# Low halves of the down weights: subtracted by GpSimd instead of VectorE

## The chip, the core and the metric

One core of a Trainium2 chip runs the whole program. The metric is the time of one execution in device microseconds, as the median of several runs. The core has five engines that run side by side and meet at semaphores: TensorE (PE) multiplies matrices, VectorE (DVE) and ScalarE (ACT) work element by element, GpSimd (POOL) can do the same and issues the indirect transfers, and SyncE (SP) issues the other DMAs here.

## The reference

The program is one block of a streaming encoder: layer norm, an input projection, two groups of attention heads, an output projection, layer norm, a mixture of experts, layer norm. What matters here is the mixture of experts. Each of the 2048 tokens picks a group and in it two of eight experts, 32 experts in all; the rows are sorted by expert into blocks of 128, and for each block

```python
def expert_block(args):
    xb, e = args
    hid = jax.nn.silu(xb @ w_e_gate[e]) * (xb @ w_e_up[e])
    return hid @ w_e_down[e]
```

is computed, where xb is 128x1024, the gate and up weights are 1024x512 each, and the down weights 512x1024. The results, times the gate of the row, are added to the tokens' rows. All of it is float32.

## The kernel before, in words

The kernel runs in phases; the edit lies in `phase_experts` (from line 2176), which handles the blocks of 128 rows one after the other. In this execution there are 46 of them. To keep float32's precision, each operand is split into a high half, which is the operand rounded to TensorE's float32 format, and a low half, which is the operand minus the high half. Each product is three matmuls: high by high, high by low, low by high. So the weights of every block are split each time, even when the block has the same expert as the one before:

- ScalarE writes the high halves: `w_hi`, 8 pieces (k = 0 to 7) of 128x1024 that hold gate and up side by side (line 2354), and `d_hi`, 4 pieces of 128x1024 of the down weights (line 2362).
- VectorE writes the low halves, raw minus high, one instruction per piece: `w_lo` (line 2425) and `d_lo` (line 2431, in `dn_lows`). Both operands of these lie in SBUF. It also makes the low halves of x (line 2436) and of the hidden tile (line 2447), and the hidden product (lines 2440 and 2443); each of these reads one operand from PSUM.
- TensorE runs `gate_up(b)` (48 matmuls, lines 2479 to 2481), turns the next block's x (line 2501), runs `down(b - 1)` (24 matmuls, lines 2492 to 2494) and turns the hidden tile of block b (line 2508). So the down product of a block runs beside the preparation of the next block.
- SP fetches the raw weights into single buffers, with `cond=fresh`: only when the expert changes. `fetch_down(b)` waits until all four `d_lo` of the block before are done, since they read `d_raw`, and `fetch_gate_up(b + 2)` comes behind it on the same queue, in four parts that each wait for two `w_lo`.
- GpSimd issues the indirect gather of the x rows (line 2309) and the indirect scatter of the results (line 2319). Ahead of each it runs a helper, `touch`: an addition of one element with itself (line 2302) that carries a semaphore.

Each engine works its instructions off in the order of the code. In `body(b)` VectorE's order is: index of a later gather, `hidden_low(b - 1)`, `dn_lows(b - 1)`, two small copies in `pick_code`, `gu_lows(b + 1)` for k = 0 to 5, the hidden product of block b, `x_low(b + 1)`, `gu_lows(b + 1)` for k = 6 and 7. ScalarE's is: output of block b - 2, `hidden_high(b - 1)`, `dn_highs(b - 1)`, `gu_highs(b + 1)` for k = 0 to 5, the sigmoid, `x_high(b + 1)`, the last two `gu_highs`. GpSimd's is: `gather(b + 2)`, `scatter(b - 2)`.

Of the kernel before, what the change touches and what calls it, by code (L numbers as in the profile page):

```python
# [12 lines left out]
ALU = mybir.AluOpType  # L13
ACT = mybir.ActivationFunctionType
AX = mybir.AxisListType
F32 = mybir.dt.float32
# [1891 lines left out]
DT = D_EXPERT // P  # L1908
# [267 lines left out]
def phase_experts(nc, sems, ident, t, route, fetch):  # L2176
# [8 lines left out]
    with ExitStack() as ctx:  # L2185
        m = Space(nc, ctx, "moe", sems)
        w_raw, d_raw = fetch["w_raw"], fetch["d_raw"]
        w_hi = m.sb("w_hi", [P, KT, 2 * D_EXPERT], F32R)
        w_lo = m.sb("w_lo", [P, KT, 2 * D_EXPERT], F32R)
        d_hi = m.sb("d_hi", [P, DT, D], F32R)  # L2190
        d_lo = m.sb("d_lo", [P, DT, D], F32R)
# [22 lines left out]
        dn_high = m.sem("dn_high")  # L2214
        dn_split = m.sem("dn_split")
# [38 lines left out]
        def is_block(b, number):  # L2254
            return isinstance(b, int) and b == number
# [7 lines left out]
        @block.sync  # L2263
        def _(sp):
            def look_up(b):

                return (sp.value_load(route["expert"][0:1, bass.ds(b, 1)], min_val=0, max_val=N_EXPERTS - 1),
                        sp.value_load(route["fresh"][0:1, bass.ds(b, 1)], min_val=0, max_val=1))

            def fetch_gate_up(b):  # L2270
                expert, fresh = look_up(b)
                for part in range(4):
                    ks = slice(part * KT // 4, (part + 1) * KT // 4)

                    wait(sp, gu_split, KT * (b - 1) + KT // 4 * (part + 1))
                    for j, name in enumerate(("w_e_gate", "w_e_up")):
                        src = t[name][0, bass.ds(expert, 1)].squeeze(0).rearrange("(k p) n -> p k n", p=P)
                        sp.dma_start(w_raw[:, ks, j], src[:, ks], cond=fresh).then_inc(gu_in[part], 16)

            def fetch_down(b):  # L2280
                expert, fresh = look_up(b)
                wait(sp, dn_split, DT * b)
                for half in range(2):
                    ks = slice(half * DT // 2, (half + 1) * DT // 2)
                    src = t["w_e_down"][0, bass.ds(expert, 1)].squeeze(0).rearrange("(k p) n -> p k n", p=P)
                    sp.dma_start(d_raw[:, ks], src[:, ks], cond=fresh).then_inc(dn_in[half], 16)

            fetch_gate_up(1)

            def body(b, slot, use):  # L2290
                if not is_block(b, 0):
                    fetch_down(b)
                fetch_gate_up(b + 2)

            block_pairs(sp, body)

        @block.gpsimd
        def _(pool):
            def touch(which, sem, count):

                wait(pool, sem, count)
                nc.gpsimd.tensor_tensor(tick[:, which:which + 1], still[:], still[:], ALU.add).then_inc(sem, 1)

            def gather(b, slot, use):

                pool.wait_ge(indexed, b + 1)
                wait(pool, x_turned, b - 1)
                touch(0, gathering, b)
                pool.indirect_dma_start(out=x[:, slot], out_offset=None, in_=t["h1"],
                                        in_offset=bass.IndirectOffsetOnAxis(ap=index[slot][:], axis=0),  # L2310
                                        bounds_check=SEQ - 1, oob_is_err=False).then_inc(x_in[slot], 16)

            def scatter(b, slot, use):

                pool.wait_ge(coded, b + 1)
                pool.wait_ge(y_copied, b + 1)
                wait(pool, y_stored[1 - slot], 16 * (use + slot))
                touch(1, scattering, b)
                pool.indirect_dma_start(out=t["acc"], in_=y[:, slot], in_offset=None,
                                        out_offset=bass.IndirectOffsetOnAxis(ap=code[slot][:], axis=0),  # L2320
                                        bounds_check=SEQ + P - 1, oob_is_err=True, compute_op=ALU.add
                                        ).then_inc(y_stored[slot], 16)

            nc.gpsimd.memset(still[:], 0.0).then_inc(cleared, 1)
            nc.gpsimd.memset(x[:, 0], 0.0).then_inc(cleared, 1)
            pool.wait_ge(cleared, 2)
            gather(0, 0, 0)
            nc.gpsimd.memset(x[:, 1], 0.0).then_inc(cleared, 1)
            pool.wait_ge(cleared, 3)
            gather(1, 1, 0)  # L2330

            def body(b, slot, use):
                gather(b + 2, slot, use + 1)
                if not (is_block(b, 0) or is_block(b, 1)):
                    scatter(b - 2, slot, use - 1)

            pairs = block_pairs(pool, body)
            scatter(2 * pairs - 2, 0, pairs - 1)
            scatter(2 * pairs - 1, 1, pairs - 1)
            for i in range(2):  # L2340
                pool.wait_ge(x_in[i], 16 * (pairs + 1))
                for part in (2 * i, 2 * i + 1):
                    pool.wait_ge(gu_in[part], 32 * (2 * pairs + 2))
                pool.wait_ge(dn_in[i], 16 * (2 * pairs))
                pool.wait_ge(y_stored[i], 16 * pairs)
# [60 lines left out]
        @block.vector  # L2406
        def _(dve):
            def pick_index(b, slot, use):

                wait(dve, x_in[slot], 16 * use)  # L2410
                nc.vector.tensor_scalar(index[slot][:], route["tokens"][:, bass.ds(b, 1)], 0.0, None,
                                        ALU.add).then_inc(indexed, 1)

            def pick_code(b, slot, use):

                wait(dve, y_stored[slot], 16 * use)
                nc.vector.tensor_scalar(gate[slot][:], route["gates"][:, bass.ds(b, 1)], 0.0, None,
                                        ALU.add).then_inc(gated, 1)
                nc.vector.tensor_scalar(code[slot][:], route["codes"][:, bass.ds(b, 1)], 0.0, None,
                                        ALU.add).then_inc(coded, 1)  # L2420

            def gu_lows(b, ks):
                for k in ks:
                    dve.wait_ge(gu_high, KT * b + k + 1)
                    nc.vector.tensor_tensor(w_lo[:, k], w_raw[:, k].rearrange("p j n -> p (j n)"),  # L2425
                                            w_hi[:, k].bitcast(F32), ALU.subtract).then_inc(gu_split, 1)

            def dn_lows(b):
                for k in range(DT):
                    dve.wait_ge(dn_high, DT * b + k + 1)  # L2430
                    nc.vector.tensor_tensor(d_lo[:, k], d_raw[:, k], d_hi[:, k].bitcast(F32),  # L2431
                                            ALU.subtract).then_inc(dn_split, 1)

            def x_low(b, slot):
                dve.wait_ge(xT_high, b + 1)
                nc.vector.tensor_tensor(xT_lo[:, slot], ps_x[:], xT_hi[:, slot].bitcast(F32), ALU.subtract).then_inc(xT_split, 1)  # L2436

            def swish(b):
                dve.wait_ge(sigmoid, b + 1)
                nc.vector.tensor_tensor(act_g[:], ps_gu[:, 0], sig[:], ALU.mult).then_inc(silu, 1)  # L2440
                dve.wait_ge(silu, b + 1)
                wait(dve, h_turned, b)
                nc.vector.tensor_tensor(hid[:], act_g[:], ps_gu[:, 1], ALU.mult).then_inc(hidden, 1)

            def hidden_low(b):
                dve.wait_ge(hT_high, b + 1)
                nc.vector.tensor_tensor(hT_lo[:], ps_h[:], hT_hi[:].bitcast(F32), ALU.subtract).then_inc(hT_split, 1)

            def body(b, slot, use):
                pick_index(b + 2, slot, use + 1)  # L2450
                if not is_block(b, 0):
                    hidden_low(b - 1)
                    dn_lows(b - 1)
                    pick_code(*before(b, slot, use))
                gu_lows(b + 1, range(0, EARLY))
                swish(b)
                x_low(b + 1, 1 - slot)
                gu_lows(b + 1, range(EARLY, KT))

            pick_index(0, 0, 0)  # L2460
            pick_index(1, 1, 0)
            gu_lows(0, range(0, 4))
            x_low(0, 0)
            gu_lows(0, range(4, KT))
            pairs = block_pairs(dve, body)
            pick_code(2 * pairs - 1, 1, pairs - 1)
            hidden_low(2 * pairs - 1)
            dn_lows(2 * pairs - 1)

        @block.tensor  # L2470
        def _(pe):
# [217 lines left out]
```

## Time and profile before

| | us |
|---|---|
| three runs, median (lowest to highest) | 2470.27 (2469.62 to 2470.92) |
| the profiled execution | 2470.16 |
| its span, first to last instruction | 2468.5 |
| TensorE busy | 2192.7 (89%) |
| VectorE busy | 1709.2 (69%) |
| ScalarE busy | 1489.7 (60%) |
| GpSimd busy | 324.4 (13%) |
| mean granted TensorE clock | 0.947 |

The profile is of one execution. Busy time counts instructions that compute or move; a timeline's row has the start in us from the start of the span, the duration in us, the engine, the line of the code, the operation and its tiles, how many of a kind followed one another, and in square brackets the idle time before it with what ended it. The experts' phase runs from about 1545 to 2411 us of the span. The granted clock is a share of TensorE's full speed: 1.00 is 2.4 GHz and 0.50 is 1.2 GHz.

### The profile page before, as it was taken

Reading aid. Unit: us, or ns where it says so; the run is one execution under the profiler, and the core shown is the slowest. Engines: PE = TensorE matmul, PEld = TensorE weight load, DVE = VectorE, ACT = ScalarE, POOL = GpSimd, SP = SyncE. Lnnn points to the kernel's source line nnn. Section 1 sums busy time; section 2 is a strip of 40 time slices with the busy share of each in tenths; the row PEclk is TensorE's granted clock in tenths of the full one; section 3 lists DMA queues with packets and bytes.
Section 4 is the critical chain, followed back from the end, with each engine's and each line's share of the span. In section 5 each row is a group of like instructions: output and inputs, shape, how many; then the busy total and the mean of one; then the engine's idle time right before and its main releaser. Section 6 shows DMA issues by size and latency. Waiting matters only on the chain. (4 is left out here: it accounts for less than half of the span.)

```text
span 2468.5 us, 35853 instructions
## 1 busy us (share of the span) xinstructions
PE 2192.7 (89%) x11294; PEld 1786.4 (72%) x11294; DVE 1709.2 (69%) x3150; ACT 1489.7 (60%) x2262; POOL 324.4 (13%) x429
## 2 busy tenths in 40 slices
PE   6999999678699989999899993799999999999970
PEld 5788888555477777777778872687888888788860
DVE  5323231288588887888643336898999999899976
ACT  4323241176577676777643330777888888788856
POOL 0112111100000000000000000222222222222211
PEclk9999999889899999999999995899999999999985
DMA  6536252533341222222043323897887969999837
GB/s 197 177 107 198 102 183 81 152 79 96 109 116 32 53 67 66 62 69 75 20 139 136 137 110 136 298 376 242 275 291 214 302 203 363 321 296 304 270 73 289
DMA packets 220553, 420.61 MB, mean 170 GB/s; under 512 B 47912, under 2 KB 97144, under 8 KB 219288
## 3 DMA queue, kind: packets, MB, share of 16 engines
q1 hardware_dynamic: 187760, 316.08, 37.9%
q0 software_dynamic: 31648, 101.89, 14.3%
q10 hardware_dynamic: 1040, 1.31, 0.2%
q8 instruction: 57, 0.93, 0.2%
q14 instruction: 48, 0.39, 0.1%
HBM read 437.68 MB, written 86.39 MB: 212 GB/s over the span
## 5 line engine op out<-in xcount | busy, mean ns | idle before, releaser
L2425 DVE TENSOR_TENSOR moe_w_lo<-fetch_w_raw,moe_w_hi 128x1024 fp32r<-128x1024 f32 x376 | 435.5, 1218 | 14.3 <-ACT moe_w_hi L2354 14.0
L2354 ACT ACTIVATE moe_w_hi<-fetch_w_raw 128x1024 fp32r<-128x1024 f32 x376 | 369.1, 1053 | 70.8 <-PEq L96 32.4
L2479 PE MATMUL moe_ps_gu<-moe_w_hi,moe_xT_hi 128*128 128x512 f32 x736 | 293.8, 399 | 4.3 <-DVE moe_xT_lo L2436 4.2
L2481 PE MATMUL moe_ps_gu<-moe_w_hi,moe_xT_lo 128*128 128x512 f32 x736 | 289.3, 393 | 0.0
L2480 PE MATMUL moe_ps_gu<-moe_w_lo,moe_xT_hi 128*128 128x512 f32 x736 | 289.0, 393 | 0.0
L1434 ACT ACTIVATE fox_p_hi<-fox_ps_t 128x512 fp32r<-128x512 f32 (+4 forms) x352 | 181.0, 530 | 108.7 <-PE fox_ps_t L1574 107.7
L1501 DVE TENSOR_TENSOR fox_p_lo<-fox_ps_t,fox_p_hi 128x512 fp32r<-128x512 f32 (+4 forms) x352 | 211.0, 611 | 28.9 <-ACT fox_p_hi L1434 28.1
L1574 PE MATMUL fox_ps_t<-ident,fox_s 128*128 128x128 f32 (+1 forms) x1216 | 199.8, 279 | 29.6 <-ACT fox_s L1427 18.8
L2431 DVE TENSOR_TENSOR moe_d_lo<-fetch_d_raw,moe_d_hi 128x1024 fp32r<-128x1024 f32 x184 | 213.1, 1221 | 10.5 <-ACT moe_d_hi L2362 7.2
L1488 DVE CUSTOM_DVE_ANT_0 fox_s<-fox_ps_r,fox_ncum 128x512 f32<-128x512 f32 (+4 forms) x352 | 193.6, 569 | 20.8 <-PE fox_ps_r L1559 13.5
L1427 ACT ACTIVATE fox_s<-fox_s,fox_ntop 128x144 f32<-128x144 f32 (+5 forms) x192 | 173.3, 904 | 48.0 <-DVE fox_ntop L1496 47.6
L1574 PEld LDWEIGHTS fox_ps_t<-ident,fox_s 128*128 128x128 f32 (+1 forms) x1216 | 141.1, 137 | 75.7 <-ACT fox_s L1427 27.4
L509 ACT ACTIVATE proj_qk_out<-proj_ps_chunk 128x512 f32<-128x512 f32 x52 | 31.1, 598 | 261.6 <-PE proj_ps_chunk L742 261.6
L2362 ACT ACTIVATE moe_d_hi<-fetch_d_raw 128x1024 fp32r<-128x1024 f32 x184 | 179.6, 1059 | 0.4 <-issue 0.4
L599 DVE TENSOR_TENSOR proj_w_lo<-ahead_raw,proj_w_hi 128x2048 fp32r<-128x2048 f32 (+1 forms) x28 | 59.9, 2140 | 160.3 <-ACT proj_w_hi L501 160.3
L740 PE MATMUL proj_ps_chunk<-proj_hT_hi,proj_w_hi 128*128 128x512 f32 x416 | 163.4, 393 | 1.4 <-ACT proj_qk_out L509 1.0
L2479 PEld LDWEIGHTS moe_ps_gu<-moe_w_hi,moe_xT_hi 128*128 128x128 f32 x736 | 139.7, 190 | 33.9 <-DVE moe_xT_lo L2436 3.5
L1558 PE MATMUL fox_ps_r<-fox_k_hi,fox_q_two 128*128 128x512 f32 (+4 forms) x352 | 140.1, 398 | 26.6 <-DVE fox_mx L1488 12.8
L1585 PE MATMUL fox_ps_o<-fox_p_hi,fox_v_two 128*128 128x512 f32 (+4 forms) x352 | 160.9, 457 | 1.9 <-issue 1.7
L742 PE MATMUL proj_ps_chunk<-proj_hT_hi,proj_w_lo 128*128 128x512 f32 x416 | 162.0, 390 | 0.0
L741 PE MATMUL proj_ps_chunk<-proj_hT_lo,proj_w_hi 128*128 128x512 f32 x416 | 161.9, 389 | 0.0
L2481 PEld LDWEIGHTS moe_ps_gu<-moe_w_hi,moe_xT_lo 128*128 128x128 f32 x736 | 139.6, 190 | 30.3
(319 smaller groups left out, 4978.8 us busy)
## 6 DMA issues: line engine op xcount, KB each, us to landing
fetch_w_raw<-in_w_e_gate_dram SPq DMA_DIRECT2D x192, 512.0 KB
fetch_w_raw<-in_w_e_up_dram SPq DMA_DIRECT2D x192, 512.0 KB
fetch_d_raw<-in_w_e_down_dram SPq DMA_DIRECT2D x92, 1024.0 KB
ahead_raw<-in_w_in_dram SPq DMA_DIRECT2D x24, 1024.0 KB, 5.2
gates_wide<-in_x_dram SPq DMA_DIRECT2D x16, 512.0 KB
h<-gates_wide POOLq DMA_DIRECT2D x16, 512.0 KB, 3.3
gates_wide<-qT SPq DMA_DIRECT2D x32, 256.0 KB, 4.1
mix_h<-h SPq DMA_DIRECT2D x16, 512.0 KB, 3.7
```

Of the source, the lines that this page charges most:

```text
L1427: nc.scalar.activation(here, here, ACT.Exp, bias=ntop[:, n % 2, j:j + 1], accum_out=part[g][:, j, c:c + 1]).then_inc(probs, 1)
L1434: nc.scalar.activation(p_hi[0:keys, k % P_SLOTS, skip:SBT], ps_t[k % T_BANKS][0:keys, skip:SBT], ACT.Copy).then_inc(p_high, 1)
L1488: nc.vector.tensor_tensor_reduce(out=s[g % 2][:, at:at + width], in0=ps_r[ring_of["row", r] % R_BANKS][:, 0:width], in1=ncum[:, h % 2, key ...
L1501: nc.vector.tensor_tensor(p_lo[0:keys, k % P_SLOTS, skip:SBT], ps_t[k % T_BANKS][0:keys, skip:SBT], p_hi[0:keys, k % P_SLOTS, skip:SBT].bi ...
L1574: done = nc.tensor.transpose(out[0:keys, j * P:(j + 1) * P], s[g % 2][:, at:at + keys], ident[:])
L2354: nc.scalar.activation(w_hi[:, k], w_raw[:, k].rearrange("p j n -> p (j n)"), ACT.Copy).then_inc(gu_high, 1)
L2362: nc.scalar.activation(d_hi[:, k], d_raw[:, k], ACT.Copy).then_inc(dn_high, 1)
L2425: nc.vector.tensor_tensor(w_lo[:, k], w_raw[:, k].rearrange("p j n -> p (j n)"), w_hi[:, k].bitcast(F32), ALU.subtract).then_inc(gu_split, 1)
L2431: nc.vector.tensor_tensor(d_lo[:, k], d_raw[:, k], d_hi[:, k].bitcast(F32), ALU.subtract).then_inc(dn_split, 1)
L2479: nc.tensor.matmul(out, xT_hi[:, slot, k], w_hi[:, k, cols], start=k == 0, stop=False)
L2480: nc.tensor.matmul(out, xT_hi[:, slot, k], w_lo[:, k, cols], start=False, stop=False)
L2481: done = nc.tensor.matmul(out, xT_lo[:, slot, k], w_hi[:, k, cols], start=False, stop=k == KT - 1)
```

## The change

`dn_lows`, the four subtractions that make `d_lo`, moves from VectorE's program to GpSimd's. In GpSimd's body it stands first, ahead of the gather and the scatter; behind the loop it stands between the last two scatters. The operands, the shapes, the semaphores `dn_high` and `dn_split` and everything on the other engines stay as they are.

```diff
@@ GpSimd
+            def dn_lows(b):
+                for k in range(DT):
+                    pool.wait_ge(dn_high, DT * b + k + 1)
+                    nc.gpsimd.tensor_tensor(d_lo[:, k], d_raw[:, k], d_hi[:, k].bitcast(F32),
+                                            ALU.subtract).then_inc(dn_split, 1)
+
             def body(b, slot, use):
+                if not is_block(b, 0):
+                    dn_lows(b - 1)
                 gather(b + 2, slot, use + 1)
                 if not (is_block(b, 0) or is_block(b, 1)):
                     scatter(b - 2, slot, use - 1)
 
             pairs = block_pairs(pool, body)
             scatter(2 * pairs - 2, 0, pairs - 1)
+            dn_lows(2 * pairs - 1)
             scatter(2 * pairs - 1, 1, pairs - 1)
@@ VectorE
-            def dn_lows(b):
-                for k in range(DT):
-                    dve.wait_ge(dn_high, DT * b + k + 1)
-                    nc.vector.tensor_tensor(d_lo[:, k], d_raw[:, k], d_hi[:, k].bitcast(F32),
-                                            ALU.subtract).then_inc(dn_split, 1)
-
                 if not is_block(b, 0):
                     hidden_low(b - 1)
-                    dn_lows(b - 1)
                     pick_code(*before(b, slot, use))
@@
             pick_code(2 * pairs - 1, 1, pairs - 1)
             hidden_low(2 * pairs - 1)
-            dn_lows(2 * pairs - 1)
```

## Rows read from the trace of the kernel before

**Rows 1.** The page, busy time (us), share of the span and instructions per engine.
```profile
PE 2192.7 (89%) x11294; PEld 1786.4 (72%) x11294; DVE 1709.2 (69%) x3150; ACT 1489.7 (60%) x2262; POOL 324.4 (13%) x429
```
**Rows 2.** Busy time of each engine by stretch, granted clock, DMA share, GB/s.
```profile
core 0: us, PE busy (x) PEld busy (x) DVE busy (x) ACT busy (x) POOL busy (x), PEclk, DMA share, GB/s
1600.00:1700.00 100.00, 95.23 (x439) 78.03 (x438) 90.24 (x101) 75.89 (x84) 21.68 (x20) 0.97 0.96 340
...
1900.00:2000.00 100.00, 100.00 (x474) 83.02 (x473) 95.72 (x109) 84.28 (x92) 25.60 (x24) 1.00 0.79 249
```
**Rows 3.** Waits, 1565 to 2410 us: total us, times, longest us.
```profile
ACT moe_w_hi L2354 <- DMA fetch_w_raw<-in_w_e_up_dram: 31.5, 26, 4.3
...
PE moe_ps_h L2508 <- DVE moe_hid L2443: 6.9, 4, 3.1
...
PE moe_ps_y L2492 <- DVE moe_d_lo L2431: 3.9, 1, 3.9
...
PE moe_ps_gu L2479 <- DVE moe_xT_lo L2436: 1.8, 4, 0.6
```
**Rows 4.** Timeline of TensorE, one block: hidden transposes, first down matmul, next transposes.
```profile
1899.81 0.60 PE L2508 MATMUL moe_ps_h<-ident,moe_hid 128*128 128x128 f32 x4
...
1911.97 0.47 PE L2492 MATMUL moe_ps_y<-moe_d_hi,moe_hT_hi 128*128 128x512 f32 x1
...
1917.54 0.60 PE L2508 MATMUL moe_ps_h<-ident,moe_hid 128*128 128x128 f32 x4
```
**Rows 5.** The hidden transposes alone: min/median/max ns, first and last start.
```profile
L2508 PE MATMUL moe_ps_h<-ident,moe_hid x184: 270/272/473, 1571.4 to 2383.5; 128*128 128x128 f32 x184
```
**Rows 6.** Timeline of VectorE, the same block.
```profile
1902.59 4.63 DVE L2431 TENSOR_TENSOR moe_d_lo<-fetch_d_raw,moe_d_hi 128x1024 fp32r<-128x1024 f32 x4 [0.26 <-ACT moe_d_hi L2362]
...
1907.26 6.89 DVE L2425 TENSOR_TENSOR moe_w_lo<-fetch_w_raw,moe_w_hi 128x1024 fp32r<-128x1024 f32 x6
...
1914.79 0.69 DVE L2443 TENSOR_TENSOR moe_hid<-moe_act_g,moe_ps_gu 128x512 f32<-128x512 f32 x1
1915.40 1.22 DVE L2436 TENSOR_TENSOR moe_xT_lo<-moe_ps_x,moe_xT_hi 128x1024 fp32r<-128x1024 f32 x1
1916.53 2.35 DVE L2425 TENSOR_TENSOR moe_w_lo<-fetch_w_raw,moe_w_hi 128x1024 fp32r<-128x1024 f32 x2
```
**Rows 7.** Timeline, GpSimd and TensorE, the end of the last block.
```profile
2385.93 1.54 POOL L2319 DMA_INDIRECT acc<-moe_y,moe_code  x1 [0.57 <-issue]
...
2387.60 0.80 PE L2492 MATMUL moe_ps_y<-moe_d_hi,moe_hT_hi 128*128 128x512 f32 x1 [3.88 <-DVE moe_d_lo L2431]
```
**Rows 8.** Groups by line, GpSimd: busy us, mean ns, idle us before.
```profile
L2325 POOL MEMSET moe_x<- 128x1024 f32 x1 | 0.9, 947 | 0.0
...
L2324 POOL MEMSET moe_still<- 1x1 f32 x1 | 0.1, 88 | 45.9 <-POOLq L96 45.9
```
**Rows 9.** Timeline, GpSimd's helper alone and beside VectorE's subtractions.
```profile
1667.10 0.22 POOL L2302 TENSOR_TENSOR moe_tick<-moe_still 1x1 f32<-1x1 f32 x1
...
1901.44 0.18 POOL L2302 TENSOR_TENSOR moe_tick<-moe_still 1x1 f32<-1x1 f32 x1 [12.64 <-DVE moe_index L2411]
...
1903.25 0.61 POOL L2302 TENSOR_TENSOR moe_tick<-moe_still 1x1 f32<-1x1 f32 x1
...
1665.97 4.74 DVE L2431 TENSOR_TENSOR moe_d_lo<-fetch_d_raw,moe_d_hi 128x1024 fp32r<-128x1024 f32 x4 [0.26 <-ACT moe_d_hi L2362]
```
**Rows 10.** Timeline of ScalarE, the block of rows 4.
```profile
1901.02 0.59 ACT L2377 ACTIVATE moe_hT_hi<-moe_ps_h 128x512 fp32r<-128x512 f32 x1
1901.49 3.90 ACT L2362 ACTIVATE moe_d_hi<-fetch_d_raw 128x1024 fp32r<-128x1024 f32 x4
1905.29 5.79 ACT L2354 ACTIVATE moe_w_hi<-fetch_w_raw 128x1024 fp32r<-128x1024 f32 x6
```
**Rows 11.** Stretch behind an idle time of TensorE, columns as in rows 2.
```profile
1685.00:1690.00 5.00, 4.94 (x12) 3.89 (x13) 5.00 (x6) 5.00 (x7) 2.07 (x3) 0.50 0.03 11
```
**Rows 12.** Timeline of TensorE, the hidden transposes ahead of that stretch.
```profile
1683.85 1.11 PE L2508 MATMUL moe_ps_h<-ident,moe_hid 128*128 128x128 f32 x4 [3.14 <-DVE moe_hid L2443]
```
**Rows 13.** Timeline of SP's queue, the block of rows 4: the down weights.
```profile
1907.51 1.05 SPq L2286 DMA_DIRECT2D fetch_d_raw<-in_w_e_down_dram  x2
```

## What the change was expected to do

> **What bounds the kernel now.** I read the page first: TensorE is busy 89% of the span, VectorE 69%, ScalarE 60%, GpSimd 13% [rows 1]. The edit lies in one stage alone, so I then read stretches of 100 us in that stage. From 1900 to 2000 us TensorE is busy all of the time at full granted clock, and VectorE 95.7%; from 1600 to 1700 us, where every block brings a new expert, the DMA engines are busy 96% and TensorE falls to 95.2% [rows 2]. The list of waits says how little TensorE loses once the stage has started: 6.9 us behind the hidden product, 1.8 behind the low half of x, 3.9 behind the low half of a down weight, 12.6 together [rows 3]. So the stage is bound by TensorE, with VectorE only a little behind it.
>
> One block's period is 1917.54 - 1899.81 = 17.73 us, from one transpose of the hidden tile to the next [rows 4]. Over the stage, from the first of these transposes to the last, there are 46 of them (184 instructions of 4) in 2383.5 - 1571.4 = 812 us: 45 periods of 18.04 us on average [rows 5]; the 0.3 above the block shown is mostly late weights.
>
> **What is removed.** Four subtractions per block leave VectorE: 4.63 us in the block shown [rows 6], out of a period that it fills almost without a gap. This alone buys at most the 12.6 us of waits, and less: ScalarE waits 31.5 us for late gate and up weights ahead of the same hidden product [rows 3], which the edit doesn't mend, and the 3.9 us are the last block's [rows 7]. So the gain is bounded by 0.5% and I take it as about zero.
>
> **What is added.** GpSimd runs the same four subtractions, 128x1024 with two SBUF inputs. No row of before shows that. Its price p is bounded by GpSimd's own rows: a fill of 128x1024 takes 947 ns, one of 1x1 88 ns, so 0.84 ns per column for one pass [rows 8]; the 1x1 addition of line 2302 takes 0.18 us where nothing holds it, which serves as the fixed part [rows 9]. Two reads, one after the other, with the write hidden: 0.18 + 2 x 0.84 = 1.9 us. Two reads and a write, nothing hidden: 0.18 + 3 x 0.84 = 2.7 us. VectorE's own 1.22 us (2.35 for two that overlap a little, 4.63 for four) [rows 6] is below both, but the fill shows that even one pass takes 0.95 here. I take the middle, 2.3 us, an estimate. The Trainium skill, GPSIMD Engine Reference, section 3.1, times a two-input fp32 instruction of 2048 columns at 4497 ns on GpSimd and 2293 on VectorE; half of the first is 2.25 us, and by it the sum below would come to about 2622 us.
>
> Taken alone, 4 x 2.3 = 9.2 us would be hidden: the first subtraction can start some 2 to 3 us into the block, and TensorE asks for the last down weight only after 16 us. The question is what VectorE does meanwhile.
>
> **Do the two engines hold each other up?** The trace before answers it with the small helper on line 2302, a 1x1 GpSimd addition with SBUF inputs that runs twice per block. With VectorE idle it takes 0.18 us. At 1903.25 it takes 0.61 us, until 1903.86; VectorE had begun a subtraction with two SBUF inputs at 1902.59, which at 1.22 us ends at 1903.81 [rows 6, 9]. The timeline has 44 helpers that met a VectorE subtraction (those of more than 0.18 us), and 43 of them ended 0.04 to 0.06 us after the end of a VectorE instruction, whether they had waited 0.04 us or 0.9. So GpSimd waits for the whole instruction and gets its turn at the boundary, even when VectorE has the next one ready. In the other direction there is one row: at 1667.10 the helper arrives just at a boundary, and VectorE's four subtractions take 4.74 instead of 4.63 us, 0.11 more [rows 9]. So VectorE waits too; whether for all of a long GpSimd instruction, the trace can't show. From below the cost of this is the 0.11 us, from above all of p for each w_lo that meets one. I take the upper end, since in the shown direction the wait is for the whole instruction.
>
> The Trainium skill, SBUF — State Buffer, section "Who interferes with whom", states that a VectorE instruction with two SBUF inputs contends with a GpSimd instruction that reads SBUF, and that the second to issue blocks until the first has finished. The 43 helpers agree for GpSimd waiting; for VectorE waiting only the 0.11 us does.
>
> **The new block.** Time 0 is the end of the hidden product on VectorE, when that is what TensorE waits for. The transpose takes 0.60, ScalarE's hT_hi reaches the d_hi instructions 0.47 after its start, and the first d_hi takes 1.05 (3.90 for four that start 0.95 apart): with 0.1 for two handovers it is out at 2.25 us. The first w_hi of the next block is out at 6.05, behind the four d_hi [rows 4, 10]. VectorE meanwhile does xT_lo and the last two w_lo of the block before, 1.22 + 2.35 less overlaps, to 3.4 us [rows 6]. Then:
> - GpSimd 3.45 to 5.75 and 5.8 to 8.1 (two subtractions, VectorE having only hT_lo and the small copies to do);
> - the first w_lo, ready at 6.1, waits 2 us; then VectorE and GpSimd alternate: w_lo to 9.4, third subtraction to 11.7, w_lo to 13.0, fourth to 15.3;
> - four w_lo in a row, 4.62 us, to 20.0; the two steps of the hidden product, 1.33 us, to 21.3.
> As a formula: 3.45 + 2 x 1.22 + 4.62 + 1.33 + 5 x 0.05 + 4p = 12.1 + 4p. If GpSimd always went first, or VectorE did, the same instructions would still be strung on one line and the sum changes by at most 1 us.
>
> TensorE in the same time: transposes, gate/up and the turning of x to 12.2, down to 17.7 [rows 4]. It then idles until 21.3, so it is no longer the bound. An idle time like that costs clock: after 3.14 us without work the granted clock fell to half (1.2 GHz) and the transpose took 1.11 instead of 0.60 us [rows 4, 11, 12]. Five us and more at half speed also eat at least 2.5 us of TensorE's slack in that block, so the next one idles less; I put 0.25 us per block on the path, half of the 0.5.
>
> **What queues behind the new waits.** GpSimd's gather and scatter now stand behind four waits and subtractions, and start after 15 us instead of 2. The gathered rows are wanted by TensorE 12 us into the next block, 33 us after time 0: covered. On SP the next down weights wait for the fourth low half, at 15.3 instead of 7.7 us [rows 4, 13], and the gate and up weights are queued behind them. ScalarE wants them at 22.4 and 26.2 us. At the 340 GB/s of 1600 to 1700 us [rows 2] 2 MB take 6.2 us and the next 1 MB 3.1, so they land at about 21.5 and 24.6, later where the scatter competes; a w_hi that is 2 us late is still hidden, as its w_lo waits for GpSimd. I cost this at nothing; without that cover it is 1 to 2 us for each block with a new expert. It also means that the 0.3 us of DMA trouble disappears under the longer block.
>
> **The end of the stage.** For the last block GpSimd issues a scatter first, to 2387.5, and TensorE had begun down at 2387.60 after the first low half [rows 7]. The four subtractions then pace or precede down at half clock: about 3 us more.
>
> **Sum.** 45 x (12.1 + 9.2 + 0.25 - 18.04) = 45 x 3.51 = 158, plus 3: 161 us. The profiled execution took 2470.16 us (span 2468.5), the median of the three runs is 2470.27, so 2631 us. With p = 1.9 the block is 19.8 us (TensorE idles too little for the clock to matter much): +79 + 3, 2552 us. With p = 2.7 it is 23.4 (0.5 for the clock in each): +241 + 3, 2714 us.
>
> **Rivals.**
> - *VectorE isn't held.* GpSimd waits for VectorE, but VectorE loses only some 0.1 us each time, as in the one row. Its chain is then 6.1 + 6.89 + 1.33 = 14.3 us against TensorE's 17.7, so TensorE stays the bound and the time is 2470, give or take the 12.6 us of waits and the later weight loads. It decides as soon as the holds are under 3.4 us per block, which is also p under 1.4 with full holds. For it: the only hold that the trace shows is 0.11 us. Against it: the helper was then nearly done. Chance 0.11: 0.07 within 0.2%, 0.04 faster.
> - *Held, but for a part of each instruction* (1 to 1.6 us instead of 2.3): 2480 to 2550 us. No row speaks for sharing; 43 helpers speak against it. Chance 0.08.
> - *GpSimd slower than 2.7 us, or late weights on top.* At p = 3.2 the block is 24.9 + 0.5, +331 us: about 2800. Nothing in the trace bounds p from above but my three passes, and a block with late weights could add its 1 to 2 us. Chance 0.09.
> - *The forecast*, both wait for whole instructions and p between 1.9 and 2.7: 2552 to 2714 us. Chance 0.72.
>
> **How the numbers follow.** The forecast's own range, 2552 to 2714 with its two prices, holds 0.72. To hold the time 8 times in 10 I take in all of the partial hold, from 2480 us: 0.80 for 2480 to 2715, which leaves out the first rival and the third. About 0.2% (5 us) is what a measurement of this kernel can tell from no change. Slower 0.89, within 0.2% 0.07, faster 0.04.
>
> **What would show it.** In the changed profile: the GpSimd subtractions at 1.9 to 2.7 us when VectorE is in hT_lo, longer when they wait; idle time of some 2.3 us before the first three w_lo; the period of the hidden transposes at 20 to 23 us instead of 17.73; TensorE waiting for the hidden product in nearly every block, with granted clock at half after it; and VectorE's share of the stage falling. If the w_lo run without gaps beside the GpSimd rows, the first rival is right and I am wrong by 160 us.

## The result, and the profile after

The changed kernel takes 2595.35 us (median; 2591.19 to 2596.34) beside 2470.6 for the kernel before in the same comparison: a ratio of 1.0501, interval 1.0482 to 1.0519, or 125 us more. The forecast was 2631 us, 161 more. So the sign, the range and the main mechanism held, and the size was 36 us too large. The profiled execution is the one of 2596.34 us, its span 2594.7.

The page's busy times and two stretches of the stage, columns as in [rows 1] and [rows 2]:

```profile
PE 2240.4 (86%) x11294; PEld 1805.7 (70%) x11294; DVE 1688.4 (65%) x2966; ACT 1498.8 (58%) x2262; POOL 917.9 (35%) x613
```
```profile
1600.00:1700.00 100.00, 90.80 (x407) 72.98 (x406) 76.34 (x70) 71.18 (x78) 82.87 (x40) 0.97 1.00 347
1900.00:2000.00 100.00, 91.10 (x418) 73.91 (x417) 79.23 (x75) 72.99 (x80) 82.96 (x39) 0.98 0.71 230
```

TensorE is no longer busy throughout: 91% where it was 100%. GpSimd went from 25.6 to 83 us in 100. VectorE lost 184 instructions of some 1.14 us, 210 us of work, and its busy time fell by only 20.8 us, from 1709.2 to 1688.4. Something made the other instructions longer. The waits, from 1565 to 2520 us, answer to [rows 3]:

```profile
...
DVE moe_gate L2426 <- DMA acc<-moe_y,moe_code: 113.8, 37, 5.1
ACT moe_w_hi L2363 <- DMA fetch_w_raw<-in_w_e_up_dram: 111.6, 73, 4.3
...
PE moe_ps_h L2509 <- DVE moe_hid L2446: 59.4, 43, 2.4
...
PE moe_ps_gu L2480 <- DVE moe_xT_lo L2439: 22.1, 41, 0.6
```

TensorE now waits for the hidden product in 43 of 46 blocks instead of 4. But the list also has two larger entries which offer themselves as causes: ScalarE waits 111.6 us for late weights (31.5 before), and VectorE's small copy of the gate waits 113.8 us for scatters. The list doesn't contain the cause itself, since a wait for the other engine inside an instruction isn't idle time. It shows in durations. First the two instructions by name, minimum, median and maximum in ns; then the timeline of VectorE and GpSimd in one block (these rows answer to [rows 6] and [rows 9]):

```profile
L2335 POOL TENSOR_TENSOR moe_d_lo<-fetch_d_raw,moe_d_hi x184: 2370/3250/3454, 1577.5 to 2517.3; 128x1024 fp32r<-128x1024 f32 x184
...
L2434 DVE TENSOR_TENSOR moe_w_lo<-fetch_w_raw,moe_w_hi x376: 1208/1215/3503, 1549.1 to 2505.4; 128x1024 fp32r<-128x1024 f32 x188
```
```profile
1995.02 3.38 POOL L2335 TENSOR_TENSOR moe_d_lo<-fetch_d_raw,moe_d_hi 128x1024 fp32r<-128x1024 f32 x1
...
1996.06 3.43 DVE L2434 TENSOR_TENSOR moe_w_lo<-fetch_w_raw,moe_w_hi 128x1024 fp32r<-128x1024 f32 x1
...
1998.35 3.40 POOL L2335 TENSOR_TENSOR moe_d_lo<-fetch_d_raw,moe_d_hi 128x1024 fp32r<-128x1024 f32 x1
...
2009.74 1.22 DVE L2434 TENSOR_TENSOR moe_w_lo<-fetch_w_raw,moe_w_hi 128x1024 fp32r<-128x1024 f32 x1
2009.94 3.29 POOL L2335 TENSOR_TENSOR moe_d_lo<-fetch_d_raw,moe_d_hi 128x1024 fp32r<-128x1024 f32 x1 [2.24 <-ACT moe_d_hi L2371]
...
2010.94 0.68 DVE L2450 TENSOR_TENSOR moe_hT_lo<-moe_ps_h,moe_hT_hi 128x512 fp32r<-128x512 f32 x1
```

A w_lo that took 1.22 us takes 3.43 beside a GpSimd subtraction, and a subtraction that takes 2.37 us alone takes 3.38. They alternate, one pair each 1998.35 - 1995.02 = 3.33 us. At 2010.94 VectorE's hT_lo, which reads one operand from PSUM, takes its usual 0.68 us in the middle of a subtraction (2009.94 to 2013.23): it isn't held. In all, the 376 w_lo are busy for 622.8 us instead of 435.5, 187 us more, against the 210 that left VectorE.

The hidden transposes, to compare with [rows 5], and one of them with its wait:

```profile
L2509 PE MATMUL moe_ps_h<-ident,moe_hid x184: 270/273/476, 1574.3 to 2503.6; 128*128 128x128 f32 x184
```
```profile
2007.61 0.66 PE L2509 MATMUL moe_ps_h<-ident,moe_hid 128*128 128x128 f32 x4 [1.84 <-DVE moe_hid L2446]
```

(2503.6 - 1574.3) / 45 = 20.65 us per block instead of 18.04. That is 45 x 2.61 = 117 us; 3 more lie ahead of the first transpose (1574.3 against 1571.4; over all runs, the kernel before among them, it starts between 1571 and 1576, so these 3 need not be the edit's) and 6 behind the last (2594.7 - 2503.6 = 91.1 against 85.0). Together they are the 126 us between the spans.

### The profile page after: what moved, and what is told of

It reads as the page before. It is cut to its first block and busy times, and to the rows that moved or that the text cites. A ratio compares the mean times of both kernels' runs of the same rounds, so it can differ in the third digit from the quotient of the medians.

```text
span 2594.7 us, 35832 instructions
## 1 busy us (share of the span) xinstructions
PE 2240.4 (86%) x11294; PEld 1805.7 (70%) x11294; DVE 1688.4 (65%) x2966; ACT 1498.8 (58%) x2262; POOL 917.9 (35%) x613
## 5 line engine op out<-in xcount | busy, mean ns | idle before, releaser
L2434 DVE TENSOR_TENSOR moe_w_lo<-fetch_w_raw,moe_w_hi 128x1024 fp32r<-128x1024 f32 x376 | 622.8, 1713 | 67.8 <-ACT moe_w_hi L2363 67.7
L2335 POOL TENSOR_TENSOR moe_d_lo<-fetch_d_raw,moe_d_hi 128x1024 fp32r<-128x1024 f32 x184 | 532.6, 2930 | 150.2 <-ACT moe_d_hi L2371 150.2
L2363 ACT ACTIVATE moe_w_hi<-fetch_w_raw 128x1024 fp32r<-128x1024 f32 x376 | 378.0, 1053 | 161.2 <-DMA fetch_w_raw<-in_w_e_up_dram 111.6
L2480 PE MATMUL moe_ps_gu<-moe_w_hi,moe_xT_hi 128*128 128x512 f32 x736 | 305.7, 415 | 24.7 <-DVE moe_xT_lo L2439 24.5
L2481 PE MATMUL moe_ps_gu<-moe_w_lo,moe_xT_hi 128*128 128x512 f32 x736 | 299.8, 407 | 0.0
L2482 PE MATMUL moe_ps_gu<-moe_w_hi,moe_xT_lo 128*128 128x512 f32 x736 | 299.0, 406 | 0.0
L1395 POOL DMA_DIRECT2D o<-fox_o x32 | 24.1, 752 | 540.6 <-DVE fox_o L1514 528.1
L1488 DVE CUSTOM_DVE_ANT_0 fox_s<-fox_ps_r,fox_ncum 128x512 f32<-128x512 f32 (+4 forms) x352 | 193.6, 569 | 20.8 <-PE fox_ps_r L1559 13.6
L2480 PEld LDWEIGHTS moe_ps_gu<-moe_w_hi,moe_xT_hi 128*128 128x128 f32 x736 | 146.3, 199 | 65.8 <-issue 30.6
L2482 PEld LDWEIGHTS moe_ps_gu<-moe_w_hi,moe_xT_lo 128*128 128x128 f32 x736 | 146.1, 199 | 32.4
L2481 PEld LDWEIGHTS moe_ps_gu<-moe_w_lo,moe_xT_hi 128*128 128x128 f32 x736 | 146.4, 199 | 30.1
```

The source lines that it names most:

```text
L1488: nc.vector.tensor_tensor_reduce(out=s[g % 2][:, at:at + width], in0=ps_r[ring_of["row", r] % R_BANKS][:, 0:width], in1=ncum[:, h % 2, key ...
L2335: nc.gpsimd.tensor_tensor(d_lo[:, k], d_raw[:, k], d_hi[:, k].bitcast(F32), ALU.subtract).then_inc(dn_split, 1)
L2363: nc.scalar.activation(w_hi[:, k], w_raw[:, k].rearrange("p j n -> p (j n)"), ACT.Copy).then_inc(gu_high, 1)
L2480: nc.tensor.matmul(out, xT_hi[:, slot, k], w_hi[:, k, cols], start=k == 0, stop=False)
L2481: nc.tensor.matmul(out, xT_hi[:, slot, k], w_lo[:, k, cols], start=False, stop=False)
L2482: done = nc.tensor.matmul(out, xT_lo[:, slot, k], w_hi[:, k, cols], start=False, stop=k == KT - 1)
```

## The experiments

The theory: both engines read SBUF in these instructions, each holds the other for a whole instruction, and VectorE's chain with its holds has become the bound. Two rivals come from the list of waits: late weights, because the fetch now waits for GpSimd's fourth subtraction; and VectorE's wait for the scatter. A third is that each subtraction on GpSimd simply costs its share.

**Weight loads cut to a few columns**, in both kernels, with all waits kept:

```diff
-sp.dma_start(d_raw[:, ks], src[:, ks], cond=fresh).then_inc(dn_in[half], 16)
+sp.dma_start(d_raw[:, ks, 0:16], src[:, ks, 0:16], cond=fresh).then_inc(dn_in[half], 16)
 ...  # and 8 columns of each gate and up load
```

> The kernel before, with every load of gate, up and down weights inside the loop cut to a few columns (so the blocks keep the first expert's weights and the results are not the experts'). All waits and queues stay. Both theories: only the late-weight blocks of before (18.5 to 21 us) go to 17.7 us: some 14 us less, about 2455 us.

> The changed kernel with the same loads cut to a few columns. Theory (VectorE is held): the block stays at 20.5 us, so 2575 to 2595 us, about 130 us above the kernel before with the same cut. Rival (later weight loads, 111.6 us of ScalarE's waits for them): the difference is gone, 2455 to 2470 us.

Measured: 2460.23 us for the kernel before, 2591.2 for the changed one (ratios to the kernel before 0.9955, 0.9938 to 0.9972, and 1.0492, 1.0475 to 1.0510). The difference between the two didn't go away, it is 131 us. The hidden transposes, first the kernel before with small loads, then the changed one:

```profile
L2508 PE MATMUL moe_ps_h<-ident,moe_hid x184: 270/272/327, 1574.6 to 2373.6; 128*128 128x128 f32 x184
```
```profile
L2509 PE MATMUL moe_ps_h<-ident,moe_hid x184: 272/273/330, 1573.1 to 2497.3; 128*128 128x128 f32 x184
```

799.0 / 45 = 17.76 and 924.2 / 45 = 20.54 us. Without a single late weight the changed block is 0.1 us shorter, and VectorE is held in every one. Late weights aren't needed for the loss, and removing them gives back 4 us, which the two intervals don't tell from nothing.

That doesn't mean that they do nothing in the changed kernel. In 20 of its 45 blocks ScalarE waits 4 us or more for gate and up weights; there the first w_lo of the six starts late, and most of them aren't held. One such block:

```profile
2038.49 9.11 DVE L2434 TENSOR_TENSOR moe_w_lo<-fetch_w_raw,moe_w_hi 128x1024 fp32r<-128x1024 f32 x6 [1.90 <-ACT moe_w_hi L2363]
```
```profile
2037.40 2.01 ACT L2363 ACTIVATE moe_w_hi<-fetch_w_raw 128x1024 fp32r<-128x1024 f32 x2 [3.71 <-DMA fetch_w_raw<-in_w_e_up_dram]
```

In these 20 blocks the holds lengthen the w_lo by 2.4 us per block on average, in the other 25 by 5.5, and yet the two kinds take nearly the same, 20.72 and 20.59 us: the two delays fill the same stretch of the block.

**Fills instead of subtractions.** GpSimd does as much work in the same place, but reads next to nothing:

```diff
-nc.gpsimd.tensor_tensor(d_lo[:, k], d_raw[:, k], d_hi[:, k].bitcast(F32), ALU.subtract).then_inc(dn_split, 1)
+touch(2, filling, 2 * (DT * b + k))
+nc.gpsimd.memset(pad[:], 0.0).then_inc(filling, 1)                       # 128x1536
+nc.gpsimd.memset(d_lo[:, k].bitcast(F32), 0.0).then_inc(dn_split, 1)     # 128x1024
```

> GpSimd's four subtractions are replaced, each by the small helper (which carries the wait) and two fills: 1536 columns of a spare tile and 1024 columns of the low half, which becomes zero, so that part of the product is left out. By the fill's rate this is 0.2 + 1.4 + 0.95 = 2.5 us per piece, as long as one subtraction alone (2.37 us), and SP, TensorE, gather and scatter wait for it as for the subtraction. But only the helper's one element is read from SBUF. Theory (VectorE is held while GpSimd reads): w_lo back at 1.2 us each but for some 0.1 us at a helper, the block at 17.7 to 18 us, 2465 to 2495 us. Rival (the longer road of the low halves: later loads, gather, scatter and semaphores; or any GpSimd work beside VectorE): within 20 us of 2595 us.

Measured: 2546.57 us (ratio 1.0303, 1.0286 to 1.0320). Neither number. The hold is gone as the theory says, shown by the first row below (w_lo by name, minimum, median, maximum ns); the fills lasted 1.38 and 0.95 us. (A fill differs from a subtraction in its operation too, and no run separates that from the reads.) Yet 77 us remain. Of the waits the scatter's is the largest, but behind it VectorE still waits for w_hi, 91 times, and ScalarE for weights:

```profile
L2437 DVE TENSOR_TENSOR moe_w_lo<-fetch_w_raw,moe_w_hi x376: 1212/1218/1228, 1550.2 to 2457.2; 128x1024 fp32r<-128x1024 f32 x188
```
```profile
...
DVE moe_gate L2429 <- DMA acc<-moe_y,moe_code: 137.2, 38, 7.2
DVE moe_w_lo L2437 <- ACT moe_w_hi L2366: 126.5, 91, 6.4
ACT moe_w_hi L2366 <- DMA fetch_w_raw<-in_w_e_up_dram: 75.7, 67, 4.0
...
ACT moe_d_hi L2374 <- DMA fetch_d_raw<-in_w_e_down_dram: 52.5, 31, 4.4
```

**Both at once**, the fills and the small loads:

> The kernel with fills in place of GpSimd's subtractions (low halves of the down weights zero, left out of the product), and with the weight loads in the loop cut to a few columns (so the blocks keep the first expert's weights). Theory (the 77 us that the fills still cost are late weights, and without SBUF reads VectorE isn't held): the block goes back to 17.7 us, 2455 to 2470 us, 120 to 135 us below the changed kernel with the same cut. Rival (GpSimd's longer road, by its semaphores and its scatter, costs by itself): stays near 2546 us.

Measured: 2463.46 us (ratio 0.9973, 0.9963 to 0.9982), and every block but the first takes 17.73 or 17.74 us. So the four runs make a table:

| | full loads | small loads |
|---|---|---|
| the kernel before | 2470 | 2460 |
| GpSimd subtracts | 2595 | 2591 |
| GpSimd fills, same length | 2547 | 2463 |

With small loads, replacing the reads gives back 128 us of 131: the hold is the whole loss there. With full loads it gives back 49, because a second delay stands close behind the first. The two don't add up: counted from the 2463 us with neither, the hold alone costs 128 us, the late weights alone 83, and both together 132.

**The late fetch alone**, in the kernel before, VectorE subtracting:

```diff
 wait(sp, dn_split, DT * b)
+if not is_block(b, 0):
+    wait(sp, gu_split, KT * (b + 1) + 6)
```

> The kernel before, VectorE subtracting, but SP's fetch of the down weights (and the gate and up weights queued behind it) also waits until six w_lo of the next block are done, so it starts at about 14 us of the block as in the changed kernel, instead of 7.7. It is the cost of the later fetch alone, with a block of 17.7 us. Theory: some 2 to 3 us on each of the blocks with a new expert, 2530 to 2570 us; hidden in the changed kernel, where the block is 20.5 us for another reason. Rival (late fetch costs nothing, so the fills cost for another reason): 2465 to 2480 us.

Measured: 2592.64 us (ratio 1.0494, 1.0476 to 1.0511), 122 us: far above my 60 to 100. In the block whose transposes start at 1990.93 the fetch is issued here, 16.4 us into it:

```profile
2007.32 1.02 SPq L2288 DMA_DIRECT2D fetch_d_raw<-in_w_e_down_dram  x2
```

It is later than in the changed kernel (2022.58, 15.0 us behind 2007.61) or with the fills (2000.70, 14.7 us behind 1985.96), and costs more. With the hold out of the way, a fetch some 7 us later than [rows 13] costs 83 us (the fills, full loads over small), and one 9 us later 122 over the kernel before, on 31 blocks with a new expert: 2.7 and 3.9 us each. Only the second of the two has the four subtractions on VectorE, so not all of the difference need be the fetch's.

**Two and one of the four on GpSimd**, the last pieces, with a semaphore of their own:

```diff
-for k in range(DT):            # GpSimd
+for k in range(DVE_DOWN, DT):
+for k in range(DVE_DOWN):      # VectorE, in its old place; DVE_DOWN is 2, then 3
```

> GpSimd makes two of the four low halves (pieces 2 and 3), VectorE the other two, with a semaphore for each. Theory: on one line VectorE ends its hidden product at 3.4 + 2 x 1.13 + 2 x 2.3 + 6.9 + 1.3 = 18.4 us, just above TensorE's 17.7, so about 45 x 0.4 plus a few us: 2475 to 2505 us. Rival (every subtraction on GpSimd costs its share): half of the 125 us, about 2533 us. Rival (late weights): their fetch is only 2 to 3 us later than before, 2475 to 2500 us, so it isn't told apart from the theory by this run alone.

> GpSimd makes only the last piece, VectorE the other three. Theory: 3.4 + 3 x 1.13 + 2.3 + 6.9 + 1.3 = 17.3 us, below TensorE's 17.7, so TensorE is the bound and the move costs nothing: 2460 to 2475 us. Rival (each subtraction costs its share): a quarter of 125 us, about 2500 us.

Measured: 2520.19 us (1.0202, 1.0187 to 1.0218) with two, 2474.88 (1.0020, 1.0011 to 1.0029) with one. So the first subtraction moved costs about 6 us (a block takes 17.8), the second 45, and the last two 75 together: not a share each, but a chain that lies hidden until it passes TensorE's 17.7 us. The run with one decides that, 2475 us where the third rival asks for 2500; two alone lies between the theory's 2505 and that rival's 2533. My estimate for two was 15 to 45 us short. The block there takes 18.9 us and VectorE's timeline has no gap in it; I had left its hT_lo and the small copies, some 0.7 us, out of that sum.

**Halves.** The subtractions cut in two, with one count of the semaphore per pair:

> The changed kernel with each subtraction of 1024 columns cut into two of 512. Theory (GpSimd's reading time and the w_lo stand on one line): each half takes about 1.25 us, the four pieces 10 us instead of 9.5, so the block is 0.4 to 0.8 us longer than 20.5: 2612 to 2635 us. Rival (the loss is the turn-taking at long GpSimd instructions, so that a w_lo which waits for a shorter one loses less): the first six w_lo are held six times for at most 1.2 us instead of three times for 2.2, but GpSimd's later pieces fall behind the hidden product: 2540 to 2590 us.

Measured: 2632.06 us (1.0658, 1.0641 to 1.0676), inside the theory's range; half a piece that isn't held takes 1.27 to 1.30 us:

```profile
L2336 POOL TENSOR_TENSOR moe_d_lo<-fetch_d_raw,moe_d_hi x368: 1267/1296/2355, 1576.7 to 2554.3; 128x512 fp32r<-128x512 f32 x184
```

But the number came about in another way, so its hit is luck. In the block from 1700.37 on the six w_lo are held by halves, and the block takes 20.64 us; in the next one no w_lo is held, and it takes 23.03:

```profile
1706.42 13.20 DVE L2436 TENSOR_TENSOR moe_w_lo<-fetch_w_raw,moe_w_hi 128x1024 fp32r<-128x1024 f32 x6 [0.48 <-ACT moe_w_hi L2365]
...
1734.91 2.36 DVE L2436 TENSOR_TENSOR moe_w_lo<-fetch_w_raw,moe_w_hi 128x1024 fp32r<-128x1024 f32 x2 [2.70 <-ACT moe_w_hi L2365]
```
```profile
1733.82 2.01 ACT L2365 ACTIVATE moe_w_hi<-fetch_w_raw 128x1024 fp32r<-128x1024 f32 x2 [3.67 <-DMA fetch_w_raw<-in_w_e_up_dram]
```
```profile
1718.83 1.04 SPq L2286 DMA_DIRECT2D fetch_d_raw<-in_w_e_down_dram  x2
```

The 17 blocks in which halves hold at least five w_lo take 20.69 us on average, hardly more than the 20.53 with whole subtractions and small loads; the other 28 take 21.85. In the block shown GpSimd's last half ends 18.2 us behind its transposes instead of 14.7, so the next fetch is issued at 18.5, and the block behind it waits for weights. Shorter holds didn't help where they met the w_lo, as there were more of them; the further 37 us stand nearly all in the other 28 blocks, and in 19 of these ScalarE waits 4 us or more for gate and up weights. A run of the halves with small loads, which would show it by itself, was not made.

**The small copies later**, behind the hidden product:

> The changed kernel with VectorE's two small copies (gate and code), which wait 113.8 us in all for the scatter, moved behind the hidden product. Theory: the first w_lo that stands behind them is held by GpSimd's second subtraction anyway, so at most 1 us per block on some blocks: 2575 to 2598 us. Rival (this new wait is what lengthens the block): most of 113.8 us comes back, about 2500 us.

Measured: 2599.22 us (1.0525, 1.0509 to 1.0542), 1 us above my range and far from the rival's 2500: nothing gained. The wait for the scatter left VectorE (1.3 us remain) and came back as ScalarE's wait for the copy, 115.7 us; TensorE's wait for the hidden product stays as it was:

```profile
ACT moe_y L2392 <- DVE moe_gate L2426: 115.7, 44, 4.5
...
PE moe_ps_h L2510 <- DVE moe_hid L2446: 62.7, 45, 2.3
...
DVE moe_gate L2426 <- DMA acc<-moe_y,moe_code: 1.3, 1, 1.3
```

**An earlier fetch**, as a try at beating both kernels: the first half of the down weights released by two low halves instead of four, in the kernel before.

> The kernel before, VectorE subtracting, with SP's fetch of the first half of the down weights released by two low halves instead of four, so 2.3 us earlier; the second half and everything behind it stay. If the 10 us that the kernel before loses to late weights hang on the start of the down weights' fetch as the late-fetch run suggests, 2460 to 2467 us, faster than both kernels. If they hang on the DMA engines' own rate in the run of new experts (96% busy there), or on the gate and up weights queued behind, 2468 to 2472 us.

Measured: 2468.29 us, ratio 0.9998, 0.9989 to 1.0007: no difference. A fetch 7 us later is expensive, a first half 2.3 us earlier is worth nothing; what the kernel before still loses to late weights doesn't hang on the start of this half. The second half and the gate and up weights behind it still waited for all four, so those are not ruled out.

## Why the prediction held, and where it missed

**The bound and the gain.** TensorE bound the stage and relieving VectorE was worth nothing: with the fills and small loads VectorE is as relieved as it can be, and the time is 2463 us, not below the 2460 of the kernel before with the same loads. This step held.

**The price p.** 2.3 us was taken; the shortest rows are 2.37. The two bounds, 1.9 and 2.7, enclose it. The Trainium skill, GPSIMD Engine Reference, section 3.1, by whose figure for 2048 columns half as many are estimated at 2.25 us, is 0.12 below.

**The hold.** I took the upper end, a whole GpSimd instruction, over the 0.11 us of the one row. The changed kernel's 3.43 us for a w_lo that takes 1.22 alone shows 2.2 us, nearly all of p, and beside GpSimd's fills, which write more and read nothing, it is gone. So the first rival, in which VectorE isn't held, falls. The Trainium skill, SBUF — State Buffer, "Who interferes with whom", has three statements that these runs bear out: the second to issue waits (3.43 and 3.38 us), a GpSimd instruction that only writes doesn't hold a VectorE instruction with two SBUF inputs (no w_lo above 1.23 us beside the fills), and a VectorE instruction with one SBUF input isn't held (hT_lo at 0.68 us).

**The sum, too large by 36 us.** The block was forecast at 12.1 + 9.2 + 0.25 = 21.55 us and took 20.65, a difference of 0.9, which is 41 us over 45 blocks. In the block from 2007.61 on it goes like this, counted from the end of the hidden product at 2007.56: the first subtraction ended at 5.7 (forecast 5.75), the fourth, which started at 2018.91 and took 3.38, at 14.7 (15.3), the next hidden product at 20.5 (21.3). Three terms were mis-sized. A pair of a w_lo and a subtraction was put at 1.22 + 2.3 + 0.1 = 3.6 us and takes 3.33, although the subtraction is 0.07 dearer: the two overlap at the change. The last four w_lo, put at 4.62 + 0.05, took 4.5. And the 0.25 us for the granted clock mostly didn't fall due: TensorE waited 1.84 us here and not 3.6, and the stretches behind it show the clock at 1.00 and not at half:

```profile
2008.00:2010.00 2.00, 1.44 (x8) 1.04 (x7) 2.00 (x3) 1.69 (x3) 0.06 (x1) 1.00 1.07 293
2010.00:2012.00 2.00, 2.00 (x11) 1.65 (x10) 1.62 (x3) 2.00 (x3) 2.00 (x1) 1.00 0.84 166
```

In the other direction, the end of the stage cost 6 us instead of 3. I had the four subtractions wait for the issue of a scatter; but that scatter first waits 5.14 us for the one before it to land, so that down starts only at 2513.22:

```profile
2508.48 0.18 POOL L2302 TENSOR_TENSOR moe_tick<-moe_still 1x1 f32<-1x1 f32 x1 [5.14 <-DMA acc<-moe_y,moe_code]
...
2513.22 0.80 PE L2493 MATMUL moe_ps_y<-moe_d_hi,moe_hT_hi 128*128 128x512 f32 x1 [9.30 <-POOL moe_d_lo L2335]
```

With the 3 us ahead of the first transposes: 161 - 41 + 3 + 3 = 126. One slip in the bounds changes nothing here: with p = 1.9 the formula gives 19.7 us and 2548, not 19.8 and 2552.

**What queues behind.** "I cost this at nothing" held in the time: 4 us between full and small loads. It held only in part for the reason given, that a late w_hi is hidden as its w_lo waits for GpSimd: in 20 of 45 blocks the w_lo wait for w_hi instead, and that those blocks come out as long as the held ones was luck. The price without the cover, 1 to 2 us for each block with a new expert, was also too small: it is 2.7 with the fills. So the first rival's time, 2470 us, was wrong too: without the hold this kernel would have taken about 2547 us, by the run with the fills, since the late weights stood ready to take over. And I didn't name the wait of VectorE's copies for the later scatter, 113.8 us in all. It is covered, as the run with the copies moved shows, but I had asked only who waits for the gather.

**How it would show.** I expected idle time before the first w_lo. It shows instead as longer instructions, on both engines, and it counts as busy: that is why VectorE's busy time fell by 20.8 us where 210 us of work had left. Half clock behind TensorE's waits, which I had listed too, doesn't show in the stretches above.

## What to carry to other kernels

Work moved to GpSimd is free only if the engine's reading time and VectorE's two-SBUF-input instructions together fit beside the bound; here 1 subtraction of 4 nearly fitted (6 us) and 4 cost 125 us. Look for such holds in the minimum and maximum durations, not in idle times or lists of waits, and test them with an equally long instruction that reads nothing. And before calling a delay covered, price it without the cover: here a second delay of 83 us stood behind the first, and removing either alone gave back 49 or 4 us.

## What the runs showed of the hardware that I had not expected

A GpSimd subtraction and a w_lo that hold each other take 3.33 us as a pair, less than the 2.37 + 1.22 = 3.59 of their rows: the change of turns costs less than nothing in the rows' terms. And in the blocks shown GpSimd got its turn after every single w_lo, though VectorE had the next one ready each time; neither engine kept the other out.
